# Reordering the opening attention layer and the dilated heads of a two-layer float32 block on one core

### What is the reference?

```python
def even_mixer(xn, w_in, rpb, q_norm, w_uq, kv_norm, w_ukv, w_o, cos_r, sin_r):
    b, s, _ = xn.shape
    hcat = xn @ w_in
    o0 = 3 * NA_WIDTH
    o1 = o0 + MLA_Q_RANK
    o2 = o1 + MLA_KV_RANK
    a_qkv = hcat[..., :o0].reshape(b, s, 3, NA_HEADS, HEAD_DIM)
    out_a = neighbourhood_attention(a_qkv[:, :, 0], a_qkv[:, :, 1], a_qkv[:, :, 2], rpb)
    c_q = rms_norm(hcat[..., o0:o1], q_norm)
    c_kv = rms_norm(hcat[..., o1:o2], kv_norm)
    k_pe = apply_rope(hcat[..., o2:][:, :, None, :], cos_r, sin_r)
    q = (c_q @ w_uq).reshape(b, s, MLA_HEADS, MLA_NOPE + MLA_ROPE)
    q = jnp.concatenate([q[..., :MLA_NOPE], apply_rope(q[..., MLA_NOPE:], cos_r, sin_r)], axis=-1)
    kv = (c_kv @ w_ukv).reshape(b, s, MLA_HEADS, MLA_NOPE + MLA_V)
    k = jnp.concatenate([kv[..., :MLA_NOPE],
                         jnp.broadcast_to(k_pe, (b, s, MLA_HEADS, MLA_ROPE))], axis=-1)
    v = kv[..., MLA_NOPE:]
    out_b = dense_attention(q, k, v, (MLA_NOPE + MLA_ROPE) ** -0.5)
    return jnp.concatenate([out_a, out_b], axis=-1) @ w_o

def odd_mixer(xn, w_in, w_o, cos_f, sin_f):
    b, s, _ = xn.shape
    hcat = (xn @ w_in).reshape(b, s, DIL_GROUPS, 3, DIL_HEADS, HEAD_DIM)
    q = apply_rope(hcat[:, :, :, 0], cos_f, sin_f)
    k = apply_rope(hcat[:, :, :, 1], cos_f, sin_f)
    v = hcat[:, :, :, 2]
    return dilated_attention(q, k, v) @ w_o
```

### What does the change do?

In the opening layer, ScalarE and no longer VectorE copies the turned keys (`mla_kT`) and the projected queries (`mla_qn`) out; the keys are turned in two parts with the `uq` projection between them; the rounding of its staged input moves earlier. The scores of the first two units are issued inside the first chunk of the values' projection, and the queries are turned inside the second. VectorE runs `soft` and `normalise` for four heads during that projection and takes the low part of the next weight chunk after it.

In the dilated layer the values of unit u follow the transposes of unit u+1, and the scores are issued two units ahead (right after the previous values) and no longer one. The narrow transposed tiles of both heads share one bank, so a unit has three copies out and no longer four; ScalarE runs the next unit's exponentials before a unit's copies, and VectorE's `soft` and `normalise` are interleaved with `output` in another order.

```diff
     down("ukv", w["ev_w_ukv"], 128, ks=1, after="kv", src="c")
-    up("na_qk", w["ev_w_in"], 768, 1, post="copy", dest="na_qk", at=1536)
-    p.add("mla_k", "mla_k", 0, 2)
+    up("na_qk", w["ev_w_in"], 768, 1, post="copy", dest="na_qk", at=1536, stages="uq")
+    p.add("mla_k", "mla_k", hs=range(0, 4), nth=0)
     down("uq", w["ev_w_uq"], 256, ncols=768, after="q", src="c")
+    p.add("mla_k", "mla_k", hs=range(4, 8), nth=1)
     natural("na_v", w["ev_w_in"], 1024, 1, dest="na_v")
...
                     if e["parts"] == 2:
-                        first = n_groups - 2 * e["slot"]
-                        e["group"] = [first + e["slot"] + 1, first + e["slot"] + 3]
+                        first = n_groups - e["slot"]
+                        e["group"] = [first + e["slot"] + 1, first + 3]
+                        n_groups += 1 + e["slot"]
                     else:
                         e["group"] = [n_groups + 1]
-                    n_groups += e["parts"]
+                        n_groups += 1
                     heads.append(e)
...
                 last_score[b] = n
-            banks = (((free, taken + 1), (free + 1, free))[i] if e["G"] == 3 else
+            banks = ((free + i, taken + 1) if e["G"] == 3 else
                      (free + i if e["paired"] else free + e["i"] % 2,))
             e["pt_prev"], e["pt"] = [], []
             for g, b in enumerate(banks):
-                e["pt_prev"].append(last_pt.get(b))
-                last_pt[b] = e["group"][g]
-                if e["G"] == 3 and (i, g) == (1, 1):
-                    e["pt_prev"][g] = heads[n - 1]["group"][0]
-                e["pt"].append(PS[:, b, 0:(2 - g) * S])
+                at = S * i if (e["G"], g) == (3, 1) else 0
+                e["pt_prev"].append(last_pt.get((b, at)))
+                last_pt[b, at] = e["group"][g]
+                e["pt"].append(PS[:, b, at:at + (2 - g) * S])
             b = e["score_banks"]
             e["scores"] = PS[:, b[0]:b[-1] + 1, :].rearrange("p b n -> p (b n)")
             width = e["w"] * TT
             at = e["R"]["sm"]
             if e["G"] == 3:
                 e["probs"] = region(at + i * width, width) if u % 2 == 0 else T[:, i * width:(i + 1) * width]
-                e["ptile"] = [region(e["R"]["pt"] + (2 * i + g) * 512, (2 - g) * S) for g in range(2)]
+                e["ptile"] = [region(e["R"]["pt"] + i * 512, 512),
+                              region(e["R"]["pt"] + 1024 + i * S, S)]
+                e["narrow"] = (region(e["R"]["pt"] + 1024, 512), PS[:, taken + 1, :])
                 e["pt_free"] = u
...
                 by_half = (ncols, ks_n) == (D, 2)
-                chunk_ready(g, 0 if by_half else 1)
+                chunk_ready(g, 0 if by_half or ks_n * ncols <= CH // 2 else 1)
                 for t in tiles:
...
                                       e["probs"][:, at:at + P], ident)
-                    last.then_inc(s_pt, 1)
+                    if part == 0 or e["slot"]:
+                        last.then_inc(s_pt, 1)
 
...
                 if st["name"] == "even":
-                    pe.wait_ge(mla_a, 2)
+                    pe.wait_ge(x_new, uq["x0"] + 4)
                 for u in st["units"][:opened(st)]:
...
                         acc_free(u0 + b)
+                        if st["dest"] == "na_v":
+                            pe.wait_ge(mla_kept, 1)
+
+                        def turn_queries():
+                            pe.wait_ge(mla_p, 3)
+                            pe.wait_ge(s_soft, 4)
+                            turn_heads(R["mla_qn"], 4, range(8))
+
                         for c in range(2):
+                            opens = c == 0 and st.get("next_attend")
+                            between = opens and (lambda: open_attention(opens))
                             if st["dest"] == "na_v" and c == 1:
-                                pe.wait_ge(mla_p, 3)
-                                turn_heads(R["mla_qn"], 4, range(8))
-                            opens = c == 1 and st.get("next_attend")
-                            between = opens and (lambda: open_attention(opens))
+                                between = turn_queries
                             if st["raised"] and (b, c) == (0, 1):
                                 between = lambda: spread(st)
                             natural_chunk(g0 + 2 * b + c, slots[c], (u0 + b) % 2, c, st["ncols"],
@@ -1032,9 +1045,8 @@
                     last.then_inc(mla_t, 1)
                 elif kind == "mla_k":
                     pe.wait_ge(mla_p, 2)
-                    for b in range(2):
-                        acc_free(u0 + b)
-                        turn_heads(R["mla_kn"], 2 * pairs[b] - 2 * b, range(4 * b, 4 * b + 4))
+                    pe.wait_ge(acc_read, u0 - 1 + st["nth"])
+                    turn_heads(R["mla_kn"], 2 * pairs[st["nth"]] - 2 * st["nth"], st["hs"])
                 elif kind == "attend":
...
                     if st["name"] == "even":
+                        pe.wait_ge(mla_kept, 2)
                         for u in us:
                             for n_ in units[u]:
                                 transposes(n_)
+                            if u == us[0]:
+                                pe.wait_ge(mla_a, 2)
                             if u + 2 in us:
...
                     elif st["name"] == "dilated":
+                        scores(us[1])
                         for u in us:
-                            if u + 1 in us:
-                                scores(u + 1)
-                            else:
-                                pe.wait_ge(s_soft, a0 + m)
-                                down_half(then, 0, 0, False)
                             for part in range(2):
                                 if part and u == us[0]:
                                     accumulators_read()
                                 for n_ in units[u]:
                                     transposes(n_, (part,))
-                            if u == us[-1]:
-                                down_half(then, 0, 1, True)
-                            values(u)
+                            if u > us[0]:
+                                values(u - 1)
+                            if u + 2 in us:
+                                scores(u + 2)
+                            else:
+                                if u == us[-2]:
+                                    pe.wait_ge(s_soft, a0 + m)
+                                down_half(then, 0, u - us[-2], u == us[-1])
+                        values(us[-1])
                     elif st["name"] == "memory0":
...
                         act.wait_ge(s_pv, e["pt_free"])
-                    A(e["ptile"][g], e["pt"][g], ACT.Copy).then_inc(s_pte, 1)
+                    dst, src = (e["ptile"][0], e["pt"][0]) if g == 0 else e["narrow"]
+                    A(dst, src, ACT.Copy).then_inc(s_pte, 1)
 
...
                                   ACT.Copy).then_inc(mla_a, 1)
-                            if not (st["led"] and starts(i, s)):
+                            if st.get("stages"):
+                                stage_early(uq)
+                            if early_c:
+                                split_hi(g0 + 1, slots[1], (0,))
+                                stage_early(early_c)
+                                split_hi(g0 + 1, slots[1], (1,))
+                            elif not (st["led"] and starts(i, s)):
                                 ahead(g0 + 2 * i + s, slots[s])
+                            if st.get("dest") == "na_v" and s == 0:
+                                for n_ in range(4):
+                                    exps(n_)
                             if st["raised"] and starts(i, s - 1 if n > 1 else 0):
...
                             stage_hi(st, j + 2, g0 + j + 2, (g0 + j) % 2)
+                    if st["name"] == "uq":
+                        for t in range(TT):
+                            if t == 0:
+                                act.wait_ge(tile_done, 3 * st["down"] + 2)
+                            else:
+                                act.wait_ge(chunk_done, g0 + n)
+                            A(region(R["mla_qn"] + t * 768, 768),
+                              PS[:, 4 + 2 * t:6 + 2 * t, :].rearrange("p b n -> p (b n)")[:, 0:768],
+                              ACT.Copy).then_inc(x_new, 2)
                 elif kind == "forget":
...
                 elif kind == "mla_k":
-                    stage_early(st["next_down"])
+                    b = st["nth"]
+                    act.wait_ge(mla_t, 2 + b)
+                    A(region(R["mla_kT"] + b * 1024, 1024)[0:96, :],
+                      PS[0:96, 2 * pairs[b]:2 * pairs[b] + 2, :].rearrange("p b n -> p (b n)"),
+                      ACT.Copy).then_inc(mla_kept, 1)
                 elif kind == "attend":
...
                     if st["name"] == "even":
-                        exps_unit(us[0])
                         act.wait_ge(chunk_done, g0)
```

(61 more changed lines are left out.)

### What did one profiled run look like?

The page is one execution under the profiler, slowest core; times in us unless marked ns, Lnnn a source line. Parts: engine busy times, 40 slices in busy tenths (PEclk is TensorE's granted clock), DMA queues, the critical chain, the costliest instruction groups (busy, mean ns, idle before and its releaser), DMA issues.

```text
span 1831.2 us, 27606 instructions
## 1 busy us (share of the span) xinstructions
PE 1801.2 (98%) x9835; PEld 1523.6 (83%) x9835; DVE 1207.5 (66%) x1533; ACT 933.1 (51%) x1399; POOL 284.3 (16%) x249
## 2 busy tenths in 40 slices
PE   9899999999999999999999999999999999999998
PEld 7678888888877888888888878888888888888886
DVE  6867745867776665566656766664667656756664
ACT  5565445434366444554545456454564445655443
POOL 1010021211201002110022740002000321010012
PEclk9999999999999999999999999999999999999999
DMA  6335555555523555555555535555556555345553
GB/s 222 113 133 184 184 190 177 184 184 184 184 94 114 176 188 199 189 178 183 185 204 179 190 138 181 186 183 192 178 182 208 183 184 183 115 157 193 189 184 137
DMA packets 215147, 320.19 MB, mean 175 GB/s; under 512 B 6041, under 2 KB 167073, under 8 KB 214945
## 3 DMA queue, kind: packets, MB, share of 16 engines
q1 hardware_dynamic: 214048, 315.80, 52.0%
q0 software_dynamic: 736, 3.15, 0.5%
q10 hardware_dynamic: 288, 0.23, 0.0%
HBM read 318.11 MB, written 1.06 MB: 174 GB/s over the span
## 4 chain that ended last, share of the span: by engine, by line
PE 92%; DVE 4%; ACT 2%; issue 1%; DMA 1%; POOL 0%; DVEq 0%; POOLq 0%; ACTq 0%
PE PS L692 26%; PE PS L697 14%; PE PS L698 14%; PE PS L699 14%; PE PS L690 13%; PE PS L686 4%; PE PS L687 2%; DVE W_lo L1436 2%; PE PS L847 1%; PE PS L830 1%; PE PS L806 1%; PE PS L768 1%; ACT U L1195 1%; PE PS L967 1%; ACT U L1205 0%
## 5 line engine op out<-in xcount | busy, mean ns | idle before, releaser
L1436 DVE TENSOR_TENSOR W_lo<-W_raw,W_hi 128x1024 fp32r<-128x1024 f32 x598 | 770.1, 1327 | 265.4 <-ACT W_hi L1118 243.2
L692 PE MATMUL PS<-XN,W_hi 128*128 128x512 f32 x2072 | 738.8, 396 | 0.0
L1118 ACT ACTIVATE W_hi<-W_raw 128x1024 fp32r<-128x1024 f32 x598 | 598.7, 1050 | 176.2 <-PE PS L699 114.0
L690 PE MATMUL PS<-XN,W_lo 128*128 128x256 f32 x2072 | 579.1, 280 | 0.0
L692 PEld LDWEIGHTS PS<-XN,W_hi 128*128 128x128 f32 x2072 | 389.4, 188 | 79.7
L690 PEld LDWEIGHTS PS<-XN,W_lo 128*128 128x128 f32 x2072 | 391.3, 189 | 13.3
L697 PE MATMUL PS<-W_hi,SX 128*128 128x512 f32 x780 | 305.2, 391 | 1.7 <-DVE W_lo L1436 1.7
L699 PE MATMUL PS<-W_hi,SX 128*128 128x512 f32 x780 | 303.5, 389 | 0.0
L698 PE MATMUL PS<-W_lo,SX 128*128 128x512 f32 x780 | 303.5, 389 | 0.0
L1131 ACT ACTIVATE T<-PS 128x512 f32<-128x512 f32 x152 | 90.9, 598 | 399.2 <-PE PS L692 399.1
L2021 POOL TENSOR_TENSOR SX<-U,SX 128x512 fp32r<-128x512 f32 (+1 forms) x96 | 125.9, 1315 | 1064.5 <-ACT SX L1188 1064.5
(11 more groups left out here) (172 smaller groups left out, 1490.5 us busy)
## 6 DMA issues: line engine op xcount, KB each, us to landing
W_raw<-in_ffn_w_gate_up SPq DMA_DIRECT2D x88, 1024.0 KB, 5.1
W_raw<-in_mlp_w SPq DMA_DIRECT2D x64, 1024.0 KB, 5.2
W_raw<-in_ffn_w_down SPq DMA_DIRECT2D x44, 1024.0 KB, 4.9
W_raw<-in_od_w_in SPq DMA_DIRECT2D x36, 1024.0 KB, 5.1
W_raw<-in_a_w_in SPq DMA_DIRECT2D x14, 1024.0 KB, 5.0
W_raw<-in_mem_w_kv SPq DMA_DIRECT2D x8, 1024.0 KB, 5.2
W_raw<-in_w_kvf SPq DMA_DIRECT2D x8, 1024.0 KB, 5.4
W_raw<-in_ev_w_in SPq DMA_DIRECT2D x6, 1024.0 KB, 5.4
```

The source lines that it names most:

```text
L690: mm(bank[:, S:], wT(W_lo, slot, k, fb), xn[:, k, 0, :], start=False, stop=False)
L692: last = mm(bank, wT(W_hi, slot, k, fb), both, start=False, stop=k == KD - 1)
L1118: A(W_hi[:, slot, halves(h)], W_raw[:, slot, halves(h)], ACT.Copy).then_inc(w_hi, 1)
L1436: V.tensor_tensor(W_lo[:, slot, halves(h)], W_raw[:, slot, halves(h)], W_hi[:, slot, halves(h)], ALU.subtract).then_inc(w_lo, 1)
```

### How fast was the old version?

| what | value |
|---|---|
| time, median of three runs | 1833.16 us (1832.89 to 1834.34) |
| profiled execution's span | 1831.2 us |
| TensorE matmul busy (PE) | 1801.2 us, 98% |
| VectorE busy (DVE) | 1207.5 us, 66% |
| ScalarE busy (ACT) | 933.1 us, 51% |
| GpSimd busy (POOL) | 284.3 us, 16% |
| granted TensorE clock, whole span | 0.998 |
| PE busy, 50 to 57 us | 4.91 of 7 us |
| PE busy, 57 to 61 us | 2.49 of 4 us |
| PE busy, 75 to 85 us | 6.79 of 10 us |
| granted clock, 80 to 85 and 85 to 90 us | 0.94 and 0.72 |
| PE busy, 500 to 600 us (dilated layer) | 98.00 of 100 us |

### What did the forecast say?

TensorE, busy 98% of the span and working in order, was taken as the bound; 1833.2 us less 7.5 (opening layer) and 3 (dilated layer) gave 1822.7 us, range 1817.0 to 1828.5 us.

### Faster or slower?

Run time went down by 0.59%.

The changed kernel takes 1821.43 us (median of four runs, 1821.14 to 1823.16) against 1833.59 us for the kernel before (median of four, 1832.89 to 1834.34): ratio 0.9941, 95% interval 0.9929 to 0.9953, 12.2 us faster. The profiled execution's span falls from 1831.2 to 1819.3 us.

What follows compares the result with a forecast made beforehand.

Steps and rivals of the forecast that it cites:

- Waits ahead of the values' projection: Opening layer: splitting the keys' turning and giving two copies to ScalarE takes back about 2 us of 3.7 us waits.
- delay of the queries' turning: Opening layer: gain falls below about 7.5 us if VectorE, with two units more under the projection, delays the queries' turning.
- The hole at the start of attention: Between the projection's last matmul and the second unit's values: softmax done under the projection removes about 4.5 us.
- The clock: Right behind the opening layer's hole, granted clock 0.72 from 85 to 90 us: filling the hole may return about 1.5 us.
- The dilated unit: Dilated layer: values one unit late hide a wait of some 0.77 us; a unit falls from 5.25 to 4.8 us.
- the layer: Dilated layer as a whole: seven times 0.45 us, about 3 us gained.

### Why was the prediction right, and where two of its steps were not?

**The main cause.** The kernel is 12.2 us faster (1833.59 to 1821.43 us; predicted 1822.7) because TensorE, which takes its work in order and bounds the whole, waits less in two short stretches. The opening layer's part alone gives 7.7 us and the dilated heads' part alone 2.5 us, between executions at the same mean granted clock (1831.25 us before, 1823.52 and 1828.78 us); the two add to the 10.0 us that the whole change gives at that clock (1821.25 us). The other 2.2 us of the medians come from falls of the clock: all four runs of the kernel before that stand beside the changed one were long, and one of the changed kernel's four. What was gained at these places reached the end: 11.95 us at the norm behind the dilated layer, 11.9 us at the end of the span.

**Waits ahead of the values' projection: forecast 2 us, measured 5.3 us.** This step failed by its size. The forecast took two waits, 2.2 us ahead of the keys' turning and 1.5 us ahead of the projection, and expected some 2 of these 3.7 us back. Both went entirely, 4.1 us with the steps around them. A third, 1.68 us ahead of the first small projection, was not counted; it went too, 1.24 us net of a new wait of 0.72 us. Two edits act on this third wait, waiting for half a weight chunk and rounding the chunk earlier; no run separates them. Of the two means that the forecast named, splitting the keys' turning and giving two copies to ScalarE, the second was not what did it: with the copies put back on VectorE in the new order the projection still started at 53.4 us (53.5 with the change, 58.9 before). What counts is the order. TensorE had waited 2.2 us until VectorE had read the last keys' chunk out of the accumulators; now the queries' projection lies in that time (read from the traces, not tested by itself). And VectorE makes the low part of the projection's weights ahead of the two window biases: with only the biases moved back ahead, the projection waited 1.02 us and the kernel took 1822.42 us, 1.2 us more.

**The copies on ScalarE.** They were worth 1.6 us, but elsewhere: with them back on VectorE the first heads' row maxima came later, and the queries' turning waited 0.97 us for them. This is the delay of the queries' turning that the prediction named as a danger, with VectorE computing two more units' softmax under the projection; ScalarE's copies are what keep it away.

**The hole at the start of attention: forecast 4.5 us, measured 2.4 us.** This step failed by its size, to the other side. The prediction moved the first two units' softmax under the projection and took the hole between the projection's last matmul and the second unit's values as filled but for TensorE's own work, about 5 us. The mechanism was right: with only that softmax put back in its old place, the 2.03 us wait was there again and the kernel took 2.1 us more at equal clock. But the hole, 9.7 us before, is still 7.3 us long. TensorE's own work in it is 5.5 us, and it waits twice for ScalarE's copies of the transposes. Ahead of the first unit's values it waits 0.78 us: ScalarE rounds a weight chunk (1.99 us) and copies the projection's second tile (0.68 us) first. Ahead of the second unit's it waits 1.04 us: ScalarE runs the third unit's exponentials first, and these had waited 1.27 us for row maxima from VectorE, which was making the low part of that chunk (2.35 us). The forecast never asked what the other two engines would be doing there.

**The clock: forecast 1.5 us, measured 1.4 to 1.5 us, but not in every execution.** Before, the granted clock fell to its lower level (0.50, that is 1.2 of 2.4 GHz) behind the hole, and the step from the second unit's values to the third's took 5.43 us; with the hole filled by eight extra matmuls and nothing else changed it stayed at 1.00 and the step took 4.07 us. Up to the norm the fall had cost 1.5 us. The prediction had worked from eight transposes behind the hole, 1.96 us against 1.25 us for eight in the dilated layer; in an execution without the fall these eight take 1.10 us. But another execution with the same open hole (2.04 us) showed no fall there and took 4.07 us as well, and the one with the filled hole fell at an earlier wait instead, where it cost nothing. So the size is shown and the cause only made likely: with the hole filled two of ten runs were long, against nine of thirteen beside them, but the interval of the ratio holds 1 (0.9984 to 1.0003). Over all runs, a mean clock under 0.999 was seen in 21 of 37 with the old opening layer, in 3 of 5 with the new one and the softmax late, and in 2 of 16 with the softmax early. The Trainium skill, page "TensorE: Matmul & The Clock Gate", section "What's actually happening", states of one and the same kernel that the number of matmuls run before the clock has risen at its start varies from run to run. Here it is a later fall that varies, in place and in whether it comes at all.

**The dilated unit: forecast 4.8 us, measured 4.62 us; the layer: forecast 3 us, measured 2.5 us.** The mechanism held: the values follow one unit late, no wait for the copy out of the transposes is left in a unit, and VectorE, busy for 4.11 us of a unit, did not hold it at 4.8 us. The wait was priced at 0.77 us and was worth 5.25 - 4.62 = 0.63 us. But the gain is not 0.63 us for each of eight units. Five steady intervals, from the transposes of the second unit to those of the seventh, took 26.4 us before and 23.2 us after, 3.2 us less. The first interval gained nothing (5.1 us both times): the first unit's values, 1.5 us of work, have left it, and a wait of 1.50 us for the softmax stands in their place. That work is done later, and from the seventh unit's transposes to the norm it takes 0.7 us longer than before. Together that is 2.5 us.

**The sum.** The prediction's three terms for the opening layer, 2, 4.5 and 1.5 us, add to 8.0 us, of which it took 7.5; with 3 us for the dilated heads that made 10.5 us. The traces give 9.2 us (of them 1.5 us clock) and 2.5 us, and 0.3 us that differ from execution to execution. The total came within 1.3 us partly by luck: two errors in the opening layer, 3.3 us too little and 2.1 us too much, pulled against each other.

### What carries over to other kernels?

When the bounding engine works in order, list every wait of the stretch before summing, then look in the queue of the engine that released it: here two long adds (1.75 us each) that stood ahead of a short urgent subtraction cost 1.2 us, and an independent projection could be moved into a wait of 2.2 us. When a hole is filled from one side, ask what the other engines do at that moment before counting it as closed: here 1.8 us of it stayed, behind ScalarE and VectorE. A software pipeline one stage deeper saves its wait in each steady unit and gives part of it back, since work that used to fill the start is done at the end: here 3.2 us against 0.7 us.

### What did the hardware show that was not expected?

Medians of this kernel are mixtures. The kernel before took 1830.9 to 1831.8 us in 11 runs at mean granted clock 0.999 and 1832.3 to 1834.5 us in 16 runs at 0.997 or 0.998; one fall of the clock can cost 1.5 us, which is more than some of the effects looked for. In the traces it came behind a wait of 2.0 us (before, and with the softmax late), behind one of 2.2 us (with the hole filled), behind one of 1.6 us in a layer that no edit touched (with the window biases moved back), and not at all with the same 2.0 and 2.2 us waits open (dilated part alone). A fall costs nothing where TensorE has to wait afterwards anyway: with the hole filled it fell between the keys' turning and the values' projection, and that stretch took 6.79 us against 6.78 us. So the mean clock sorts runs only roughly. Steps between marks inside one trace gave differences to a tenth of a microsecond, where the intervals of the whole time were 3.5 to 6 us wide.
